# First key loads packed with their x into two transfers of 8 KB rows, with new slots for them; the last x columns in two pieces, not five

### Which function is being tuned?

```python
proj = jnp.einsum('bsd,de->bse', x, w_in[layer])          # x 512 x 2048, w_in 2048 x 5120
q, k, v, glu_in = ...                                     # 1024, 1024, 1024, 2048 columns
attn = _diff_attention(q, k, v, lam, rel_bias)            # 8 heads, causal
conv = _conformer_conv(glu_in, ...)                       # GLU, 31 taps, layer norm, swish
mix  = jnp.einsum('bse,ed->bsd', jnp.concatenate([attn, conv], axis=-1), w_out[layer])
x    = _layer_norm(DEEPNORM_ALPHA * x + mix, ln1_g[layer], ln1_b[layer])
ffn  = _peer(x, ...)       # per token and head 16 rows of u and v, of 16384 x 2048 tables
x    = _layer_norm(DEEPNORM_ALPHA * x + ffn, ln2_g[layer], ln2_b[layer])
```

### Which lines change?

The host builds a new input `first_rows` for each core: two blocks of 128 partitions x 8 KB. Block 0 holds k-tiles 0 and 1 of x (all 512 columns) and the weights of K unit 0; block 1 holds the weights of K unit 1 and k-tiles 2 and 3 of x. They land in the upper half of slot 0 with the lower half of slot 1, and in the upper half of slot 1 with the lower half of slot 2. The following loads take slots 3, 4 and 5, then 0 and 2. ScalarE and VectorE split x of these four k-tiles one k-tile at a time, between the weights' parts; GpSimd copies the last 64 columns of each to `x_tail`, and slots 0 and 2 are refilled after that. The last 96 columns of k-tiles 4 to 15 come in one transfer ahead of the first G load; the first 416 columns of k-tiles 4 to 15 keep their three pieces and places.

```diff
@@ -119,9 +119,12 @@
 SC_BANKS = (6, 7)
 TAIL = 96
 REST = T - TAIL
-PARTS = ((0, 2), (2, 4), (4, 8), (8, 12), (12, 16))
+STAGED = 2 * UK
+PARTS = ((4, 16), (4, 8), (8, 12), (12, 16))
 LAST_REST = ("G", 20)
-PART_AT = {("K", 0): 0, ("K", 1): 1, ("G", 2): 2, ("G", 4): 3, ("G", 6): 4, ("K", 2): 2, ("K", 4): 3, ("K", 6): 4}
+TAIL_AT = ("G", 0)
+REST_AT = {("K", 2): 1, ("K", 4): 2, ("K", 6): 3}
+FIRST_SLOT, STAGE_SLOTS = 1, (0, 2)
 
 
 SLOTS = 4 * TOPK
@@ -151,7 +154,7 @@
     return WIDE[w] if w < len(WIDE) else max(v, WIDE[-1])
 
 
-FREE_AT = ([-1] * RAW_SLOTS + [at("K", 12 + n // 2) for n in range(KEY_SLOTS)]
+FREE_AT = ([-1, -3, -1] + [-2] * (RAW_SLOTS - 3) + [at("K", 12 + n // 2) for n in range(KEY_SLOTS)]
            + [at("O", 0)] + [at("O", 3)] * 3 + [at("O", 7)] + [at("K", 14)] * LATE_KEY_SLOTS + [at("X", 7)])
 
 
@@ -169,12 +172,10 @@
 
 def window_parts(u, tail, rest):
 
-    kind, n = unit(u)
-    i = PART_AT.get((kind, n))
-    if i is not None and (kind == "G" or n < 2):
-        tail(i)
-    if i is not None and kind == "K":
-        rest(i)
+    if unit(u) == TAIL_AT:
+        tail(0)
+    if unit(u) in REST_AT:
+        rest(REST_AT[unit(u)])
 
 
 class Steps:
@@ -192,7 +193,7 @@
             self.eng.wait_ge(self.sem, self.total - behind)
 
 
-def layer(nc, x_tailT, x_restT, x_loads, x_own, par, lam_rows, weights, rel_bias_t,
+def layer(nc, first_rows, x_tailT, x_restT, x_loads, x_own, par, lam_rows, weights, rel_bias_t,
           gb_first, keys_t, peer_u, peer_v, gb_second, out):
     bias_rows = nc.dram_tensor("bias_rows", [HEADS, BV], F32, kind="Internal")
 
@@ -323,6 +324,17 @@
     ring = sorted(range(ROOMS), key=lambda s: max(l for l in range(UNITS // 2) if slot_of[l] == s))
     u_slots, v_slots = ring[0:1] + ring[2:5], ring[1:2] + ring[5:]
 
+    assert slot_of[0] == FIRST_SLOT and tuple(slot_of[4:6]) == STAGE_SLOTS
+    stages = [place(f"stage{n}", [P, D], F32, RAW + FIRST_SLOT * SLOT_BYTES + (2 * n - 1) * UK * CB * 4)[0] for n in range(2)]
+
+    def stage_x(kt):
+        n = kt // UK
+        col = ((n + n + kt % UK) * CB) if n else kt * CB
+        return stages[n][:, col:col + CB]
+
+    def stage_w(n):
+        return stages[n][:, (1 - n) * UK * CB:(2 - n) * UK * CB].rearrange("p (j c) -> p j c", j=UK)
+
     def row_buffer(s):
         return raw[s][:, :, :].rearrange("p j c -> p (j c)")
 
@@ -334,10 +346,13 @@
             return ctx.enter_context(nc.semaphore(name))
 
 
-        tail_in, rest_in = ([sem(f"{n}_in{i}") for i in range(len(PARTS))] for n in ("tail", "rest"))
+        tail_in, rest_in = sem("tail_in"), [sem(f"rest_in{i}") for i in range(len(PARTS))]
+        stage_in = [sem("stage_in")]
+        stage_hi, stage_lo, stage_own = sem("stage_hi"), sem("stage_lo"), sem("stage_own")
         tail_hi, tail_lo, rest_hi, rest_lo = sem("tail_hi"), sem("tail_lo"), sem("rest_hi"), sem("rest_lo")
-        first_in, first_hi, first_lo = [sem(f"first_in{n}") for n in range(UK)], sem("first_hi"), sem("first_lo")
+        first_hi, first_lo = sem("first_hi"), sem("first_lo")
         raw_in = [sem(f"raw_in{s}") for s in range(ROOMS)]
+        stage_in.append(raw_in[FIRST_SLOT])
         unit_hi = sem("unit_hi")
         unit_lo = sem("unit_lo")
         unit_used = sem("unit_used")
@@ -426,31 +441,31 @@
                 elif homes[s] == EX:
 
                     sp.wait_ge(p_ps, HEADS)
+                elif s in STAGE_SLOTS:
+
+                    sp.wait_ge(stage_lo, 2 + UK * STAGE_SLOTS.index(s))
+                    sp.wait_ge(stage_own, STAGE_SLOTS.index(s) + 1)
                 elif s >= RAW_SLOTS:
 
                     sp.wait_ge(unit_used, FREE_AT[s] + 1)
                 sp.dma_start(row_buffer(s), source(l)).then_inc(raw_in[s], 16)
 
-            def load_x(i, dst, src, arrived):
+            def load_tail(i):
                 k0, k1 = PARTS[i]
-                sp.dma_start(dst[:, k0:k1, :], src[:, k0:k1, :]).then_inc(arrived[i], 16)
+                sp.dma_start(x_tail[:, k0:k1, :], x_tailT[:, k0:k1, :]).then_inc(tail_in, 16)
 
             def load_rest(i):
-                if i < len(PARTS) - 1:
-                    load_x(i, x_rest, x_restT, rest_in)
+                k0, k1 = PARTS[i]
+                sp.dma_start(x_rest[:, k0:k1, :], x_restT[:, k0:k1, :]).then_inc(rest_in[i], 16)
 
             def load_window(u):
-                window_parts(u, lambda i: load_x(i, x_tail, x_tailT, tail_in), load_rest)
+                window_parts(u, load_tail, lambda i: None if i == len(PARTS) - 1 else load_rest(i))
                 if unit(u) == LAST_REST:
-                    load_x(len(PARTS) - 1, x_rest, x_restT, rest_in)
-
-
-            load_window(0)
-            for n in range(UK):
-                tile = slice(n * CB, (n + 1) * CB)
-                sp.dma_start(row_buffer(slot_of[0])[:, tile], source(0)[:, tile]).then_inc(first_in[n], 16)
-            load_window(1)
-            sp.dma_start(row_buffer(slot_of[0])[:, UK * CB:], source(0)[:, UK * CB:]).then_inc(raw_in[slot_of[0]], 16)
+                    load_rest(len(PARTS) - 1)
+
+
+            for n in range(2):
+                sp.dma_start(stages[n][:, :], first_rows[n]).then_inc(stage_in[n], 16)
             for l in range(1, UNITS // 2):
                 load_window(2 * l)
                 load(l)
@@ -510,6 +525,15 @@
                     pool.wait_ge(v_used, j - len(v_slots) + 1)
                 gather(peer_v, v_slots, v_in, j)
 
+            def stage_own_rows(n):
+
+                pool.wait_ge(stage_in[n], 16)
+                for kt in range(n * UK, (n + 1) * UK):
+                    last = nc.gpsimd.tensor_copy(x_tail[:, kt, TAIL - OWN:TAIL], stage_x(kt)[:, T - OWN:T])
+                last.then_inc(stage_own, 1)
+
+            stage_own_rows(0)
+            stage_own_rows(1)
             pool.wait_ge(par_in, PARAMS)
             for h in range(HEADS):
                 mask_bias(h)
@@ -532,14 +556,23 @@
 
         @block.scalar
         def _(act):
+            def stage_high(kts):
+                for kt in kts:
+                    nc.scalar.activation(actT[:, kt, 0, :], stage_x(kt), ACT.Copy).then_inc(stage_hi, 1)
+
             def high(u):
                 l = u * UK // LK
-
                 if u == 0:
-                    act.wait_ge(first_in[0], 16)
-                    nc.scalar.activation(hi[:, 0, 0, :], unit_raw(0)[:, 0, :], ACT.Copy).then_inc(first_hi, 1)
-                    act.wait_ge(first_in[1], 16)
-                    nc.scalar.activation(hi[:, 0, 1, :], unit_raw(0)[:, 1, :], ACT.Copy).then_inc(unit_hi, 1)
+                    act.wait_ge(stage_in[0], 16)
+                    stage_high([0])
+                    nc.scalar.activation(hi[:, 0, 0, :], stage_w(0)[:, 0, :], ACT.Copy).then_inc(first_hi, 1)
+                    stage_high([1])
+                    nc.scalar.activation(hi[:, 0, 1, :], stage_w(0)[:, 1, :], ACT.Copy).then_inc(unit_hi, 1)
+                    return
+                if u == 1:
+                    act.wait_ge(stage_in[1], 16)
+                    stage_high([2, 3])
+                    nc.scalar.activation(hi[:, 1, :, :], stage_w(1), ACT.Copy).then_inc(unit_hi, 1)
                     return
                 act.wait_ge(raw_in[slot_of[l]], 16 * slot_of[:l + 1].count(slot_of[l]))
                 n = wide_before(u)
@@ -548,7 +581,7 @@
                 nc.scalar.activation(hi[:, n % HI_SLOTS, :, :], unit_raw(u), ACT.Copy).then_inc(unit_hi, 1)
 
             def tail_high(i):
-                act.wait_ge(tail_in[i], 16)
+                act.wait_ge(tail_in, 16)
                 kts = slice(*PARTS[i])
                 nc.scalar.activation(actT[:, kts, 0, REST:T], x_tail[:, kts, :], ACT.Copy).then_inc(tail_hi, 1)
 
@@ -813,8 +846,11 @@
                 w = parts(u)
                 for kk in range(UK):
                     kt = r * UK + kk
-                    if kk == 0 and ("K", r) in PART_AT:
-                        pe.wait_ge(rest_lo, PART_AT["K", r] + 1)
+                    if kt < STAGED:
+                        pe.wait_ge(stage_lo, kt + 1)
+                    elif kk == 0 and ("K", r) in REST_AT:
+                        pe.wait_ge(rest_lo, REST_AT["K", r])
+                        pe.wait_ge(tail_lo, 1)
                     if u == 0 and kk:
                         wait_low(pe, 0)
                     for c in range(4):
@@ -840,8 +876,8 @@
                 w = parts(u)
                 for kk in range(UK):
                     kt = r * UK + kk
-                    if kk == 0 and ("G", r) in PART_AT and b == 0:
-                        pe.wait_ge(tail_lo, PART_AT["G", r] + 1)
+                    if kt == STAGED:
+                        pe.wait_ge(tail_lo, 1)
                     if b >= 2 and kt == 0:
                         pe.wait_ge(glu_out, b - 1)
                     for n, (wi, ai) in enumerate(PRODUCTS):
@@ -860,8 +896,8 @@
 
             def query_unit(u, b, r):
                 if b == 0 and r == 0:
-                    for i in range(len(PARTS)):
```

(26 more changed lines are left out.)

### Where does the old version spend its time?

The page is one execution under the profiler, slowest core; times in us unless marked ns, Lnnn a source line. Parts: engine busy times, 40 slices in busy tenths (PEclk is TensorE's granted clock), DMA queues, the critical chain, the costliest instruction groups (busy, mean ns, idle before and its releaser), DMA issues.

```text
span 719.8 us, 5870 instructions; the slowest of 8 cores (711.3 to 719.8 us)
## 1 busy us (share of the span) xinstructions
PE 511.7 (71%) x2142; PEld 256.2 (36%) x2142; DVE 368.8 (51%) x670; ACT 139.2 (19%) x247; POOL 145.9 (20%) x150
## 2 busy tenths in 40 slices
PE   7889989999999999718655454656555555554554
PEld 6667646678477845203111010111111111111112
DVE  3675879997411012545565846734444444443444
ACT  4565453425322210301010100100000000000001
POOL 1001000020000000235233432433332233333300
PEclk9999999999999999959956665565656566555567
DMA  8999998769999999999999999999999999999992
GB/s 226 318 331 294 320 325 283 206 164 275 325 340 336 335 321 338 333 336 339 329 331 337 336 334 333 331 337 338 337 336 332 333 334 341 331 341 326 336 342 81
DMA packets 33789, 225.36 MB, mean 313 GB/s; under 512 B 3928, under 2 KB 4952, under 8 KB 7392
## 3 DMA queue, kind: packets, MB, share of 16 engines
q0 software_dynamic: 18432, 134.23, 55.0%
q1 hardware_dynamic: 12912, 84.15, 35.9%
q10 hardware_dynamic: 2416, 6.61, 3.9%
HBM read 224.43 MB, written 0.54 MB: 313 GB/s over the span
## 4 chain that ended last, share of the span: by engine, by line
DMA 51%; PE 33%; DVE 6%; issue 5%; POOL 2%; ACT 1%; SPq 0%; DVEq 0%; ACTq 0%
DMA raw<-peer_u,idx 42%; PE psum L822 6%; PE psum L884 6%; PE psum L835 6%; DMA raw<-weights 5%; PE psum L923 4%; DMA raw<-peer_v,idx 3%; PE psum L848 3%; POOL raw L496 2%; PE psum L907 2%; PE psum L858 2%; DVE junk L1419 1%; PE psum L964 1%; PE psum L974 1%; DVE raw_low L1136 1%
## 5 line engine op out<-in xcount | busy, mean ns | idle before, releaser
L1096 PE MATMUL psum<-raw,spread 128*64 128x512 f32 x512 | 202.1, 933 | 165.7 <-DMA raw<-peer_v,idx 153.4
L1419 DVE SCALAR_TENSOR_TENSOR junk<-raw,x 128x2048 f32<-128x2048 f32 x64 | 146.6, 2291 | 183.7 <-DMA raw<-peer_u,idx 183.7
L1096 PEld LDWEIGHTS psum<-raw,spread 128*64 128x64 f32 x512 | 48.6, 187 | 317.6 <-DVE spread L1428 183.2
L496 POOL DMA_INDIRECT raw<-peer_u,idx x64 | 60.1, 939 | 351.3 <-DVE junk L1419 222.4
L1136 DVE TENSOR_TENSOR raw_low<-raw,hi 128x1024 fp32r<-128x1024 f32 x55 | 65.2, 1222 | 48.9 <-ACT hi L548 48.9
L797 ACT ACTIVATE gelu<-dots 128x1 f32<-128x1 f32 x64 | 12.5, 202 | 347.9 <-DVE junk L1419 347.8
L496 POOL DMA_INDIRECT raw<-peer_v,idx x64 | 70.5, 1102 | 19.5 <-issue 18.6
L548 ACT ACTIVATE hi<-raw 128x1024 fp32r<-128x1024 f32 x55 | 55.6, 1054 | 47.8 <-DMA raw<-weights 42.1
L822 PE MATMUL psum<-actT,hi 128*128 128x512 f32 x128 | 41.2, 404 | 6.9 <-DVE raw_low L1129 3.6
L480 POOL TENSOR_TENSOR bias_t<-bias_t,pars 128x512 f32<-128x512 f32 x8 | 11.2, 1398 | 169.3 <-DMA bias_t<-bias_rows 169.3
L848 PE MATMUL psum<-hi,actT 128*94 128x512 f32 x128 | 40.0, 394 | 2.6 <-DVE raw_low L1136 2.5
(11 more groups left out here) (184 smaller groups left out, 498.8 us busy)
## 6 DMA issues: line engine op xcount, KB each, us to landing
raw<-weights SPq DMA_DIRECT2D x71, 1024.0 KB, 16.7
raw<-x_loads SPq DMA_DIRECT2D x4, 1024.0 KB, 17.0
x_rest<-x_restT SPq DMA_DIRECT2D x3, 832.0 KB, 17.9
bias_t<-bias_rows ACTq DMA_DIRECT2D x16, 128.0 KB, 7.4
gb<-gb_second ACTq DMA_DIRECT2D x1, 1024.0 KB, 12.0
gb<-gb_first ACTq DMA_DIRECT2D x1, 1024.0 KB, 13.0
keysT<-keys_t ACTq DMA_DIRECT2D x1, 1024.0 KB, 10.9
raw<-peer_u,idx POOLq DMA_INDIRECT x64, 22.4
```

What stands on the lines that cost most here:

```text
L496: nc.gpsimd.indirect_dma_start(row_buffer(slots[s]), None, table[0], bass.IndirectOffsetOnAxis(idx[:, j:j + 1], 0)).then_inc(arrived[s], 16)
L1096: last = nc.tensor.matmul(psum[h * OWN:(h + 1) * OWN, ACC[b], :], spread[:, j % SPREADS, :], row_buffer(v_slots[j % len(v_slots)])[:, (2 * ...
L1419: nc.vector.scalar_tensor_tensor(junk[:, :], row_buffer(u_slots[s]), 1.0, x1[:, :], ALU.mult, ALU.mult, accum_out=dots[:, j:j + 1]).then_i ...
```

### How fast was the old version?

| | before |
|---|---|
| time, median of 3 runs | 719.58 us (719.18 to 721.24) |
| time of the profiled execution | 721.68 us |
| its span, slowest core (core 6) | 719.8 us |
| spans of the 8 cores | 711.3 to 719.8 us |
| granted TensorE clock by core, mean | 0.776 to 0.804 |
| DMA over the span of core 6 | 225.36 MB, mean 313 GB/s |
| busy, core 6 | PE 511.7 us (71%), DVE 368.8 us (51%), ACT 139.2 us (19%), POOL 145.9 us (20%) |

### Faster or slower?

About level: a run takes 0.29% less time than it did.

The changed kernel took 719.32 us (median of 21 runs, 717.51 to 736.56). The kernel before, run 21 times beside it, took 721.24 us. The ratio of the compared runs is 0.9971, with a 95% interval from 0.9961 to 0.998: faster by 0.29%, or 2.1 us of 721.24. In some executions of either kernel one die is slower at a lower granted clock (up to 753.4 us), and the compared runs leave these out.

What follows compares the result with a forecast made beforehand. The prediction took the input transfers to set the pace at the start: 6.4 us to win in DMA, less some 2 us of latency, so 4.4 us, about 70% counted as 3.1 us, giving 716.5 us, range 713.0 to 720.3 us.

Steps and rivals of the forecast that it cites:

- The first 1 MB lands at 6 us and the first matmul starts near 8.2 us: At the start: 1 MB lands at about 1 + 2 + 3.1 = 6 us; TensorE starts near 8.2 us, not 11.3.
- Small rows make the slow start: First input transfers: rows of 384 B, 1664 B and 2 KB cause the slow start; 8 KB rows replace them.
- 70% of 4.4 us: First 10 us of DMA: 6.4 us less some 2 us of latency is 4.4 us; about 70% counted, 3.1 us.
- An early shift mostly passes to the end: Later stretches alternate between TensorE and full DMA, so most of an early shift reaches the end; about 70% counted.
- With no gap behind TensorE's warm-up (matmuls on ones) the clock drop goes: TensorE at 10 to 20 us: the granted clock of 0.83 goes, as the first matmul follows the warm-up without a gap.

Runs made afterwards that it cites:

- run 21: Not a label but a count: the kernel before, unchanged, was run 21 times beside the changed kernel; 721.24 us.

### Why the prediction had the direction right, and the cause and the size wrong

The forecast was 716.5 us, 3.1 us under the 719.58 us then known. Measured were 719.32 us beside 721.24 us for the kernel before, a ratio of 0.9971 (0.9961 to 0.998), so about 2 us. The direction was right, the gain forecast at 3.1 us was 2.1 us (1.4 to 2.8), and the cause that it named was wrong.

Two things are needed below. The slowest core scatters by some us, so the side experiments, which ran on two other chips, are compared by the mean of the eight cores' spans, called the cores' mean; by the slowest core none of them differs clearly from the kernel before on its chip. A K load is 1 MB of weights for the keys.

- *The first 1 MB lands at 6 us and the first matmul starts near 8.2 us.* Core 6 had 6.27 and 8.33 us. The mean of the cores was 9.23 us, against 11.36 us before, so the other cores gained less.
- *Small rows make the slow start.* This is the step that failed. With the two new transfers made of 2 KB rows in place of 8 KB rows, 2.12 MB had come by 10 us against 2.20 MB, and the time was the same (712.66 us both). A 2 KB packet in the quiet takes 84 ns and one of 8 KB 309 ns, so 24 and 27 GB/s for each engine. The Trainium skill, in "DMA: Bandwidth & Descriptors" under Specifications, asks for 512 B or more for line rate, which these two numbers agree with. The rows of x were not as small as the forecast had them either: its packets in the kernel before are of 768 and 3328 B, not 384 and 1664 B, and the last 96 columns in one transfer are 128 packets of 4608 B, not 1536 rows of 384 B.
- *What the runs showed in its place: reading the weights array in the first microseconds is slow.* The kernel before does that from about 4 us, and its 2 KB packets take 340 to 450 ns where 84 is usual. The kernel before with nothing changed but the source of its first load, a dense input of its own, had 1.37 MB by 8 us in place of 0.79 MB, and started TensorE at 9.02 in place of 11.10 us. The changed kernel with its first weights taken from the weights array again moved 126 GB/s from 4 to 8 us, as the kernel before did (124), against 245 with the dense input (core 6 in each; 279 in the changed kernel on its own chip); its first matmul fell back to 11.72 us. Cutting the same new input into eight transfers of 2 KB pieces kept most (221 GB/s). So most of the gain in the start comes from the first weights being read out of another input, not from the row length, packing or number of the transfers. Why the weights array is slow at first was not found. The new input is small and each core has its own, while the weights array is large and all cores read the same part; no run separates these. It may also be the first reading of that array that is slow, whenever it comes: with the dense input the 8 KB packets of the weights array that started from 10 to 10.5 us, among the first of that array, took 522 ns in the mean, and in the kernel before, which had read the array for 7 us by 11 us, its first 8 KB packets took 309 ns. The cost would then be put off in part. This was not tested either.
- *70% of 4.4 us: what the DMA engines could have moved more in the first 10 us.* Here the size was off, and already at 10 us. The sum took 335 GB/s from 2 us on, so 2.7 MB by 10 us; the changed kernel had 2.06 MB in the mean of the cores. The 8 KB packets of the new input took 570 to 850 ns from 5.5 to 8 us, against 309 ns in the quiet. By 10 us the change had moved 0.79 MB more, 2.4 us at 335 GB/s. By 15 us the lead was 0.45 MB, 1.3 us: on core 6 the kernel before moved 398 and 411 GB/s from 10 to 15 us in its two profiles, and the changed kernel 320 and 328 in its two. The changed kernel also reads its first full weight loads there: its 8 KB packets took 450 to 530 ns in the mean from 11 to 13 us, against 309 to 313 before. After that the lead grew again, to 0.74 MB at 50 us, and it was 2.1 us at the time when 12 MB have come (42.6 to 40.5 us). So the term of 3.1 us measured 2.1 us.
- *An early shift mostly passes to the end.* Right, for a shift of everything: a delay of 3.45 us put ahead of the transfers and TensorE's warm-up cost 3.30 ± 0.36 us. In the first pair of profiles TensorE was 2.8 us ahead at the end of the first K load, 3.4 us at the first gather of table rows near 290 us, and the spans were 3.1 us shorter (all in the mean of the cores), so the lead of these two executions also passed nearly whole. That it is more than the 2.1 us of the compared runs fits the executions: the profiled one of the kernel before was 0.4 us over its median, that of the changed kernel 1.2 us under. What does not pass whole is a lead of the first matmul alone: with the dense input it was 2.1 us, and the cores' mean fell by 0.73 ± 0.25 us. On another chip the changed kernel gained 1.55 ± 0.32 us in the cores' mean.
- *With no gap behind TensorE's warm-up (matmuls on ones) the clock drop goes.* It went on all six cores that had it (0.5 of full clock, 1.2 GHz, for 3.4 us, starting from 11 to 13 us), and one other core had it there. But the kernel before on another chip had it on two cores only. Later drops stayed: the kernel before has one on five cores, starting at 34 to 43 us, and the changed kernel on six, at 33 to 36 us, behind a wait that the forecast did not have: VectorE stood in order before the bias rows, whose parameters land at 31 us. No cost of this wait was found: with the bias work moved behind the second K load it was gone, two cores still had a drop at 38 to 41 us, and the kernel took 713.53 us against 712.66 us (cores' mean 0.47 ± 0.46 us more), because TensorE then waited 2.2 to 3.1 us for the second K load itself.

The main cause of the measured outcome: the first load, 1 MB, no longer comes from the weights array, which is slow to read in the first 8 us. The transfers run 2.1 us ahead when 12 MB have come; they bound the kernel up to there, as TensorE's wait for the second K load shows, and about these 2 us reach the end. The source alone is shown to be worth less than the whole: 0.73 ± 0.25 us in the kernel before, and 0.87 ± 0.31 us between two forms of the changed kernel, one cut into eight transfers and one that takes the weights from the weights array again. The rest of the 2.1 us is not assigned to any part of the change.

The lead at 12 MB orders the kernels better than the start of TensorE does. Against the kernel before on the same chip, the dense input was 0.9 us ahead at 12 MB, with the first matmul 2.1 us earlier, and gave 0.73 ± 0.25 us; the eight transfers 0.9 us ahead, first matmul 0.5 us earlier, 1.07 ± 0.25 us; the weights array as source again 0.5 us ahead, first matmul 0.6 us later, 0.20 ± 0.25 us. That link rests on differences near their errors, with one profile for each kernel, and is not shown more sharply than this.

### What carries over to other kernels?

When transfers bound a kernel's start, count the bytes that have arrived at the end of the bound stretch, not the first landing or the first matmul: a lead of 0.79 MB at 10 us was 0.45 MB at 15 us and 0.74 MB at 50 us, and a first matmul 2.1 us earlier gave 0.73 us with the dense input. Before row lengths are blamed for a slow start, compare how long packets of one size take early and late, and change the source alone. A new wait with a clock drop behind it can be free, if the engine would otherwise wait for data a few us later. A single pair of profiles can overstate a gain: the spans of this one differ by 3.1 us in the mean of the cores, and the compared runs gave 2.1.

### What did the runs show of the hardware?

- Packets of one size differ about fourfold in the first microseconds by the array that they read: 2 KB from the weights array 340 to 450 ns at 5.5 to 8 us (290 to 410 on another chip), 85 to 170 ns from a small input of each core's own at the same time (three kernels).
- After a slow start core 6 moved 398 to 417 GB/s from 10 to 15 us (three profiles), with all eight cores at it: their mean was 385 and 407 GB/s in the two profiles of the kernel before, and near 330 from 15 to 50 us. The Trainium skill, "HBM Reference", Specifications (TRN2), gives 358 GB/s to each of two cores that stream at once; the trace shows more for these 5 us, and less later.
- The DMA share reads 0.86 to 1.06 in both the slow and the quick start, at 102 and at 279 GB/s: that engines are busy does not say that they move data.
